# Expert lists as products of place marks and token rows, and the shared expert's down product at the end of a hybrid decoder step

### What is the reference?

```python
h = layer_norm(DEEPNORM_ALPHA * x + mixed, ln1_g, ln1_b)
eidx, ew = route(h2d, w_router, router_bias)          # 6 of 64 experts a token
ffn = routed_experts(h2d, eidx, ew, w_exp_gate, w_exp_up, w_exp_down) \
    + swiglu(h2d, w_sh_gate, w_sh_up, w_sh_down)      # the shared expert
return layer_norm(DEEPNORM_ALPHA * h + ffn.reshape(B, L, D), ln2_g, ln2_b)
```

### What does the change do?

Three marks are made on VectorE for each group of three tiles: `ranked` (a one at each pair's place in its expert's list) and `placed` (the token's number, and its weight, in the expert's column). PE sums their products over the 18 pairs of a group, 54 in all, into one PSUM tile that holds all experts' lists. The lists in HBM are still written, for the overflow blocks; the last three tiles' writes and the loads of the overflow lists move into `experts`, on GpSimd. Empty places now hold a row number out of bounds, which a gather leaves out. `base` begins as h, stored beside `h_rows`; weights are divided by ALPHA. The shared down product of tiles 0 and 1 follows the last expert on PE, that of tiles 2 to 8 is in `finish`, where VectorE joins it with ALPHA times the sum.

```diff
             for t in range(NT):
                 sp.wait_ge(h_ok, t + 1)
                 sp.dma_start(h_rows[tok(t), :], z[0:n_of(t), t % 3, :]).then_inc(h_out_s[t % 3], 16)
+                sp.dma_start(base[tok(t), :], z[0:n_of(t), t % 3, :]).then_inc(base_out[t % 3], 16)
                 if t + 3 < NT:
 
                     sp.wait_ge(turned, 2 * t + 2)
                     sp.wait_ge(h_out_s[t % 3], 16 * (t // 3) + 16)
+                    sp.wait_ge(base_out[t % 3], 16 * (t // 3) + 16)
                     x_rows(t + 3)
-
-            def h_again(t):
-                sp.wait_ge(h_out_s[t % 3], 16 * (t // 3) + 16)
-                sp.dma_start(hb[0:n_of(t), t % 3, :], h_rows[tok(t), :]).then_inc(hb_in[t % 3], 16)
-            for t in range(3):
-                h_again(t)
-            for n, t in enumerate(ORDER):
-                sp.wait_ge(base_ok, n + 1)
-                sp.dma_start(base[tok(t), :], again(t)[0:n_of(t), t % 3, :]).then_inc(hb_out[t % 3] if t < 6 else z_out, 16)
-                if 1 <= n <= 3:
-                    sp.wait_ge(hb_out[n - 1], 16)
-                    h_again(n + 2)
...
-            for t in range(NT):
+            for t in range(NT - G):
                 if t % G == 0:
                     pool.wait_ge(slot_ok, t // G + 1)
                 for k in range(TOPK):
                     g.indirect_dma_start(tok_list, bass.IndirectOffsetOnAxis(ap=slot_c[:, t, k:k + 1], axis=0), entry[:, t, k, :], None).then_inc(listed, 16)
-            pool.wait_ge(listed, 16 * TOPK * NT)
-            pool.dma_start(lst[:].rearrange("e t two -> e (t two)"), tok_list.rearrange("(e t) two -> e (t two)", t=TOK)[0:NE, 0:2 * P]).then_inc(lst_in, 16)
             for s in range(3):
                 pool.wait_ge(h_out_s[s], 48)
-
-            pool.wait_ge(y_done, NT)
+            pool.wait_ge(l_done, NT // G)
             for s in range(3):
                 pool.wait_ge(g_ok, s + 1)
-                g.indirect_dma_start(xg[s][:], None, h_rows, bass.IndirectOffsetOnAxis(ap=g_idx[s][:, 0:1], axis=0)).then_inc(x_in_e[s], 16)
+                g.indirect_dma_start(xg[s][:], None, h_rows, bass.IndirectOffsetOnAxis(ap=g_idx[s][:, 0:1], axis=0), bounds_check=XT - 1, oob_is_err=False).then_inc(x_in_e[s], 16)
...
             scores(NT - 1)
             gate(1)
             gate(2)
+            act.wait_ge(x_turned, 1)
+            s_.copy(xT[:, 0, 0:4, :].rearrange("p k n -> p (k n)"), T[:, 0, :]).then_inc(xT_act, 1)
             act.wait_ge(bk, BK_STEPS)
             act.dma_start(meta[0:P, :], meta_i[:]).then_inc(meta_out, 16)
             act.dma_start(meta[P:P + 1, 0:1], nblk_i[0:1, :]).then_inc(meta_out, 16)
-            act.wait_ge(x_turned, 1)
-            s_.copy(xT[:, 0, 0:4, :].rearrange("p k n -> p (k n)"), Y[1][:, 0, :]).then_inc(xT_act, 1)
             act.wait_ge(meta_out, 32)
...
+
+            def build(b):
+
+                T0 = G * b
+                if b == 0:
+                    dve.wait_ge(y_done, NT)
+                else:
+                    dve.wait_ge(l_done, b)
+                v.tensor_tensor(ranked[:], iota[:].unsqueeze(1).broadcast_to([P, G * TOPK, P]),
+                                r6[:].rearrange("p t k -> p (t k)").unsqueeze(2).broadcast_to([P, G * TOPK, P]), ALU.is_equal).then_inc(built, 1)
+                v.tensor_tensor(placed[:, :, 0:NE], oh[:], v6[:].unsqueeze(2).broadcast_to([P, G * TOPK, NE]), ALU.mult).then_inc(built, 1)
+                v.tensor_tensor(placed[:, :, NE:2 * NE].rearrange("p (t k) e -> p t k e", t=G), oh[:].rearrange("p (t k) e -> p t k e", t=G),
+                                entry[:, T0:T0 + G, :, 1].unsqueeze(3).broadcast_to([P, G, TOPK, NE]), ALU.mult).then_inc(built, 1)
...
+                dve.wait_ge(l_done, NT // G)
+                v.tensor_scalar(list_u[:, 0:NE], T[:, 0, 0:NE], spare[:, 0:1], None, ALU.add).then_inc(lists_ok, 1)
+                v.tensor_copy(list_w[:, 0:NE], T[:, 0, NE:2 * NE]).then_inc(lists_ok, 1)
                 dve.wait_ge(lists_ok, 2)
                 for s in range(3):
                     v.tensor_copy(g_idx[s][:], list_u[:, s:s + 1]).then_inc(g_ok, 1)
...
+            build(0)
             choose(1)
             swished(0)
             place(1)
+            build(1)
             choose(2)
             swished(1)
             place(2)
+            build(2)
             counted()
-            shared(0)
-            shared(1)
+            first_lists()
+            swished(2)
             overflow()
-            swished(2)
-            for i in range(2, NT):
-                shared(i)
-                if i == 5:
-                    first_lists()
             dve.wait_ge(x_turned, 2)
-            v.tensor_copy(xT[:, 0, 4:8, :].rearrange("p k n -> p (k n)"), Y[1][:, 1, :]).then_inc(xT_dve, 1)
+            v.tensor_copy(xT[:, 0, 4:8, :].rearrange("p k n -> p (k n)"), T[:, 1, :]).then_inc(xT_dve, 1)
...
+            def lists(b):
+
+                pe.wait_ge(hT_ok, 2 * NT)
+                pe.wait_ge(built, 3 * b + 3)
+                for i in range(G * TOPK):
+                    mm = t_.matmul(T[:, 0, 0:2 * NE], ranked[:, i, :], placed[:, i, :], start=b == 0 and i == 0, stop=b == NT // G - 1 and i == G * TOPK - 1)
+                mm.then_inc(l_done, 1)
...
             ranks(1)
             router(NT - 1)
+            lists(0)
             gate_up(1, (2, 3, 0, 1))
             ranks(2)
-            pe.wait_ge(act_ok, 2)
-            down(0)
-            down(1)
-            gate_up(2, (2, 3, 0, 1))
-            down(2)
-            pe.wait_ge(act_ok, 3)
-            for i in range(3, NT):
-                down(i)
-                if i == 5:
-                    pe.wait_ge(lst_in, 16)
-                    for q in range(2):
-                        t_.transpose(Y[1][:, q, 0:NE], lst[:, :, q], ident[0:NE, 0:NE]).then_inc(lists_T, 1)
+            lists(1)
+            gate_up(2, (2, 3))
+            lists(2)
+            gate_up(2, (0, 1))
 
             pe.wait_ge(lists_ok, 2)
             pe.wait_ge(x_in_e[0], 16)
             for q in range(2):
                 for k in range(4):
-                    mm = t_.transpose(Y[1][:, q, k * P:(k + 1) * P], xg[0][:, (4 * q + k) * P:(4 * q + k + 1) * P], ident[:])
+                    mm = t_.transpose(T[:, q, k * P:(k + 1) * P], xg[0][:, (4 * q + k) * P:(4 * q + k + 1) * P], ident[:])
                 mm.then_inc(x_turned, 1)
             pe.wait_ge(gu_in[0], 16)
             pe.wait_ge(xT_act, 1)
+            pe.wait_ge(a1_ok, 3)
             for k in range(KD):
                 if k == 4:
                     pe.wait_ge(xT_dve, 1)
...
             more = quads(sp)
-            sp.wait_ge(over_clear, 1)
-            with sp.Fori(0, more) as r:
-                for s in range(W):
-                    first = number(sp, sp.snap(r * W + s), 1, LIST - P)
-                    sp.dma_start(over[:, bass.ds(sp.snap(r * W + s), 1), :].rearrange("p o two -> p (o two)"),
-                                 tok_list[bass.ds(first, P), :]).then_inc(over_in, 16)
-                wait_alone(sp, over_in, sp.snap(r * (16 * W) + 16 * W))
-            sp.sem_inc(over_ok, 1)
...
             for s in range(3):
-                pool.wait_ge(hb_out[s], 32)
-            pool.wait_ge(z_out, 48)
+                pool.wait_ge(base_out[s], 48)
             for s in range(W):
                 gather(s + 4, (s + 3) % W, 2 * s if s else None)
                 if s >= 2:
                     add_rows(s - 1, 16 * (s - 2) if s > 2 else None, s % 2, s - 2)
+                if s < 3:
+                    t = NT - 3 + s
+                    for k in range(TOPK):
+                        g.indirect_dma_start(tok_list, bass.IndirectOffsetOnAxis(ap=slot_c[:, t, k:k + 1], axis=0), entry[:, t, k, :], None).then_inc(listed, 16)
+            pool.wait_ge(listed, 16 * TOPK * NT)
+            pool.wait_ge(over_clear, 1)
+            with pool.Fori(0, more) as r:
+                for s in range(W):
+                    first = number(pool, pool.snap(r * W + s), 1, LIST - P)
+                    pool.dma_start(over[:, bass.ds(pool.snap(r * W + s), 1), :].rearrange("p o two -> p (o two)"),
+                                   tok_list[bass.ds(first, P), :]).then_inc(over_in, 16)
+                wait_alone(pool, over_in, pool.snap(r * (16 * W) + 16 * W))
+            pool.sem_inc(over_ok, 1)
             with pool.Fori(1, more + (NE // W - 1)) as r:
                 for s in range(W):
...
-
-
-def finish(nc, pages, acc_in, early, ln2_in, out_p, out_s):
+            for t in range(2):
+                for c in range(2):
+                    for k in range(2):
+                        mm = t_.matmul(GX[t][:, c, :], shared_aT[:, k, t * P:(t + 1) * P], w_sd[:, k, c * 512:(c + 1) * 512], start=k == 0, stop=k == 1)
+                mm.then_inc(shared_done, 1)
...
+        @block.tensor
+        def _(pe):
+            for t in range(2, NT):
+                n = rows(t)
+                if t >= 4:
+                    pe.wait_ge(joined, t - 3)
```

(140 more changed lines are left out.)

16 lines of the change are left out of this document (1 added, 15 removed).

### What did one profiled run look like?

One profiled execution on the slowest core, in us unless ns is written; L12 is line 12 of the kernel. 1 busy time (PEld: TensorE's weight loads), 2 busy tenths in 40 slices (PEclk: granted clock), 3 DMA queues, 4 the chain that ended last, 5 costly groups with the idle time before them and its releaser, 6 DMA issues. The chain is left out here.

```text
span 1861.8 us, 24777 instructions
## 1 busy us (share of the span) xinstructions
PE 1771.9 (95%) x8764; PEld 1215.9 (65%) x8764; DVE 694.4 (37%) x1482; ACT 418.5 (22%) x846; POOL 349.1 (19%) x287
## 2 busy tenths in 40 slices
PE   7999999999989999999999999999999999999990
PEld 7999999999755557988864444444444444444440
DVE  3112433452455556555784222222222222222225
ACT  3112222322345554111100111111111111111114
POOL 0000330421200000001075112112222222222213
PEclk9999999999999999999999999999999999999995
DMA  6331633432312217452253699999999999999966
GB/s 214 97 101 60 184 117 108 151 109 104 125 37 66 62 42 264 180 163 76 77 214 95 241 384 386 379 380 379 364 369 374 366 372 362 367 365 363 360 171 217
DMA packets 133020, 411.62 MB, mean 221 GB/s; under 512 B 17620, under 2 KB 79092, under 8 KB 115332
## 3 DMA queue, kind: packets, MB, share of 16 engines
q1 hardware_dynamic: 108418, 319.77, 45.8%
q0 software_dynamic: 21504, 73.87, 15.2%
q10 hardware_dynamic: 3026, 17.04, 2.3%
HBM read 339.11 MB, written 73.96 MB: 222 GB/s over the span
## 5 line engine op out<-in xcount | busy, mean ns | idle before, releaser
L2467 PE MATMUL e_G<-wb,pages 128*128 128x512 f32 x1072 | 472.9, 594 | 3.4 <-DMA wb<-in_w_exp_gu 3.1
L2467 PEld LDWEIGHTS e_G<-wb,pages 128*128 128x128 f32 x1072 | 204.1, 191 | 261.0 <-issue 261.0
L2458 PE MATMUL e_Y<-mixT,e_aT 128*128 128x512 f32 x544 | 245.9, 595 | 1.8 <-ACT e_aT L2329 1.8
L2300 POOL DMA_INDIRECT d_base<-e_y_sb,e_s_idx x68 | 107.6, 1583 | 584.6 <-DMA d_base<-e_y_sb,e_s_idx 521.0
L2458 PEld LDWEIGHTS e_Y<-mixT,e_aT 128*128 128x128 f32 x544 | 98.0, 190 | 100.4 <-issue 99.8
L1291 PE MATMUL banks<-x_hi,gw_hi 128*128 128x352 f32 x464 | 151.5, 327 | 1.4 <-DVE r_srg L1083 1.4
L180 PE MATMUL banks<-w_hi,x_hi 128*128 128x244 f32 x512 | 142.8, 279 | 10.0 <-DVE x_lo L234 8.6
L1291 PE MATMUL banks<-x_hi,gw_lo 128*128 128x352 f32 x464 | 149.0, 321 | 0.0
L1291 PE MATMUL banks<-x_lo,gw_hi 128*128 128x352 f32 x464 | 148.9, 321 | 0.0
L180 PE MATMUL banks<-w_hi,x_lo 128*128 128x244 f32 x512 | 141.9, 277 | 0.0
L180 PE MATMUL banks<-w_lo,x_hi 128*128 128x244 f32 x512 | 141.6, 277 | 0.0
(11 more groups left out here) (394 smaller groups left out, 2673.0 us busy)
## 6 DMA issues: line engine op xcount, KB each, us to landing
wb<-in_w_exp_gu SPq DMA_DIRECT2D x64, 2048.0 KB, 12.7
mixT<-in_w_exp_dn SPq DMA_DIRECT2D x68, 1024.0 KB, 7.0
gw_sb<-in_w_gate SPq DMA_DIRECT2D x20, 512.0 KB, 6.5
d_proj<-o_sb SPq DMA_DIRECT2D x8, 1098.0 KB, 5.6
d_gateT<-r_g_out ACTq DMA_DIRECT2D x16, 528.0 KB, 2.6
pages<-in_cache_both SPq DMA_DIRECT2D x64, 128.0 KB, 2.0
wb<-in_w_exp_gu ACTq DMA_DIRECT2D x4, 2048.0 KB, 17.0
w_sb<-in_w_in SPq DMA_DIRECT2D x7, 976.0 KB, 10.8
```

The source lines that it names most:

```text
L2300: g.indirect_dma_start(base, bass.IndirectOffsetOnAxis(ap=s_idx[s][:, 0:1], axis=0), y_sb[:, c, :], None, compute_op=ALU.add).then_inc(y_o ...
L2458: mm = t_.matmul(Y[q][:], aT[:, c, k, :], w_d[:, s, k, q * 512:(q + 1) * 512], start=k == 0, stop=k == 1)
L2467: mm = t_.matmul(G[c], xT[:, c, k, :], w_gu[s][:, :, k, :], start=k == 0, stop=k == KD - 1)
```

### How long did it take before?

| | before |
|---|---|
| median of 3 runs | 1861.06 us (1858.83 to 1861.1) |
| the profiled execution's own time | 1863.64 us |
| its span | 1861.8 us |
| PE busy | 1771.9 us (95%) |
| PE weight load busy | 1215.9 us (65%) |
| VectorE (DVE) busy | 694.4 us (37%) |
| ScalarE (ACT) busy | 418.5 us (22%) |
| GpSimd (POOL) busy | 349.1 us (19%) |
| from 1100 to 1800 us | PE 700.00 of 700 us, DMA share 1.01 |
| last PE product | ends at about 1817.2 us |
| granted TensorE clock from 1818 to 1824 us, from 1824 on | 0.76, 0.50 |
| first load of `base` in `finish`, first ScalarE pass | 1826.95 us, 1832.27 us |

### Faster or slower?

The kernel now needs 0.73% more time.

The changed kernel takes 1875.24 us (median of 10 runs, 1872.05 to 1879.26) against 1861.84 us before (10 runs beside them). The ratio is 1.0073, with a 95% interval of 1.0061 to 1.0084: slower by 13.4 us. The prediction said 1867 us, 1856 to 1879.

The account below looks back on a forecast made before the run. The prediction took PE to bound the kernel up to its last expert, with VectorE and ScalarE alternating in the layer norm after it. Its sum: 1861 - 9 before the last expert + 15 at the end = 1867 us, range 1856 to 1879.

Parts of the forecast that it names:

- 4 us of waits for weights: In the experts' stage: weight refills need no longer wait for the overflow lists, so perhaps 4 us of starting stalls go.
- The gain before the experts: Before the last expert: products off PE and fewer refill stalls against list products and a wait, net 9 us, uncertain by 6.
- nine down products of the shared expert: In the middle of the kernel: the change takes these off PE, saving about 31 us.
- the list products: On PE in the middle: 54 products, 108 records, each loading a full 128x128 block in 0.192 us, at least 20.7 us.
- the overflow chain: Between the last shared half and the first expert's second half: VectorE's chain makes PE wait an estimated 5 us.
- The join in the last layer norm: At the end: another 1.22 us VectorE pass per tile, about 4.2 us a tile against 2.51, 15 us more over nine tiles.
- The prediction's strongest way to a faster kernel: Experts start 20 us earlier, the join costs only 12, end at 1853 us; faster by over 0.2% was given 0.16.

### Why was the prediction right on the total, and where its sum was wrong?

The forecast was 1867 us, slower, with a range up to 1879. The kernel took 1875.24 us. The direction was right, but that the total lies in the range was luck: one term of the sum was left out and two were priced too high. By the two profiles the stage of the experts came out 22 us dearer than forecast, the part before it 11 us cheaper and the last layer norm 4 us cheaper.

**The main cause of the slowdown: list writes among the first experts.** The last 18 indirect list writes moved from the trunk, the stage before the experts, where GpSimd then had 22 us of idle time, to between the first gathers of the experts' stage. With these writes put back into the trunk and nothing else changed, the kernel took 1859.19 us, 16.0 us less, and was level with the kernel before. Each write takes 0.96 us of GpSimd, and the next instruction follows 0.30 us later. With the writes there, the first addition of weighted rows to the sum was issued at 1046.0 us, against 1039.5 with them in the trunk, and landed 17.2 us later; the second, with six more writes between the two, landed 21.1 us after its issue, and over the whole kernel the median is 10.7. The output of the experts has two buffers, each free only when its addition has landed. PE waited 7.0, 5.0 and 2.5 us between 1080 and 1109 us, and the work behind the waits took 5.1 us more, at a granted clock that averaged 0.79 from 1080 to 1120 us. The prediction spoke of the experts' stage only as a place where 4 us of waits for weights would be won. That wait did go (3.1 us, with 1.8 us of slower records behind it), but the stage lost 18.2 us in all. This is the step that failed: the move of the writes onto GpSimd's path was put at nothing, while in this stage GpSimd's order of issue decides when buffers come free and when gathers start.

The Trainium skill, "DMA: Bandwidth & Descriptors", section "SWDGE vs HWDGE vs iDMA", says that only one software queue is allocated for what GpSimd issues; its section "Two DMAs through the same engine are not ordered" says that within one queue of one DMA engine descriptors start in order, though they are pipelined. The late landings behind the writes (17.2 and 21.1 us, against a median of 10.7) are in keeping with it, but no run shows the queue itself, and the last of these writes had been issued 9 us before the second addition. How much of the 16.0 us is issue time on GpSimd and how much is that queue was not separated.

**The overflow loads on GpSimd were not the cause by themselves.** With their waits they hold GpSimd from 1065.7 to 1093.9 us in the changed kernel, and the waits of 5.0 and 2.5 us of PE are for a gather and an addition issued right behind them. With the writes in the trunk the loads still hold up the next gather there, from 1054 to 1076 us, and PE has no wait beyond 2.0 us. With the loads moved back to SyncE as well, the time was 1861.57 us, 2.4 us more and not clear of noise. So no cost of the loads alone shows; together with the writes they may have one. How the 16.0 us divide between writes and loads was not measured, since no kernel had the loads moved back and the writes left among the experts.

**The gain before the experts was undersized.** The prediction took nine down products of the shared expert off PE (31 us), added 108 records of the list products at 0.192 us each (20.7 us) and 5 us of waiting for the overflow chain, and expected some 5 us there and 4 later. The first expert transposes came 16.0 us earlier. The mis-sized term is the list products: 36 records take 4.1 to 4.3 us, 0.114 us each, so 12.5 us in all and 8 less than allowed. The duration of a weight load in the trace is not its spacing; the rows overlap. The rest of the gain was in no term of the sum: PE's waits of 1.1, 1.9 and 1.1 us between the shared expert's products went too, against 2.2 us lost to slower records behind the overflow chain. The Trainium skill, "TensorE: Matmul & The Clock Gate", section "LDWEIGHTS (loading the stationary operand)", gives columns / 1.2 as the ns of a load, from which 107 ns can be estimated for 128 columns. The spacing of 114 ns lies near this estimate, the 192 ns of the row does not.

**The overflow chain was right.** VectorE's work on the numbers of the overflow blocks now comes just before the first expert's second half on PE. A wait of 5 us was predicted and 5.12 us measured, and the eight records behind it took 5.88 us instead of 3.67. With the chain moved ahead of the shared expert's last VectorE passes, where VectorE is idle for 9.5 us, and nothing else changed, the kernel took 1868.24 us, 7.0 us less.

**The join in the last layer norm was right in kind and 4 us too high.** The join is VectorE's added pass, which puts the shared expert's products to the sum. The prediction said nine tiles at 1.7 us, 15 us. The pace went from 2.51 to 4.11 us a tile (the pass takes 1.21 us, and the last pass of a tile now waits 0.33 us for GpSimd), and the layer norm, from the first load of the sum to the end, grew by 11.0 us. With join and shared products left out, the kernel took 1864.27 us, 11.0 us less: the full cost is on the path. From the first tile's last pass to the last tile's it took 31.7 us instead of 18.7, 13.0 more; but the first tile's last pass came 1.6 us sooner after the first load of the sum, since its statistics no longer wait behind the next tile's, and the tail was 0.4 us shorter. PE began there at half clock (granted 0.53 from 1834 to 1838 us, 1.00 in the 5 us after) and took 9.08 us for its first 16 records against 7.03, but did not hold VectorE up, which shows no wait for PE there.

Together: -16.0 + 18.2 + 11.0 = 13.2 us, the difference of the spans. The prediction's strongest way to a faster kernel, an earlier start of 20 us with a join of 12, came close for the first part (16.0) and the last (11.0); with the list writes in the trunk it is nearly what happened, at 1859.19 us instead of 1853, level with the kernel before.

### What carries over to other kernels?

Before moving indirect DMAs to another stage, count what GpSimd has to issue there at what time, against the number of buffers that wait for it; an engine that is busy 19% of the whole span can be the one that sets the pace for 60 us. A pass moved from under a busy PE to the tail costs its full length there, times the tiles, and more if it brings a new wait (1.60 us a tile here for a pass of 1.21 us). Price many small products by the spacing of their records, not by the duration of one row.

### What did the runs show of the hardware?

- An indirect write of 128 entries of 8 bytes occupies GpSimd 0.96 us, hardly less than a gather of 128 rows of 4 KB (1.04 us); the next instruction follows 0.30 us later.
- Among such writes, from 1024 to 1080 us with the DMA engines' busy share at 0.98, two additions to HBM rows landed 17.2 and 21.1 us after issue; the median over the kernel was 10.7 us.
- Full 128x128 float32 weight loads shown as 192 ns followed each other every 114 ns in the list products.
- After waits of 5.1 and 7.0 us, PE's next eight 512-column records took 5.9 and 5.2 us instead of 3.6, and 6.3 us after waits of 5.0 and 2.5 us with only transposes between them. A wait of 2.0 us in the kernel with the writes in the trunk was followed by eight records of the usual 3.67 us.
